# Another order of VectorE's and ScalarE's work around the paired down-projection products of a ConvFFN

**Profile.** One profiled execution on the slowest core, in us unless ns is written; L12 is line 12 of the kernel. 1 busy time (PEld: TensorE's weight loads), 2 busy tenths in 40 slices (PEclk: granted clock), 3 DMA queues, 4 the chain that ended last, 5 costly groups with the idle time before them and its releaser, 6 DMA issues.

```text
span 2794.5 us, 47277 instructions
## 1 busy us (share of the span) xinstructions
PE 2598.3 (93%) x18583; PEld 1855.9 (66%) x18583; DVE 1776.1 (64%) x2600; ACT 1101.4 (39%) x1601; POOL 729.5 (26%) x729
## 2 busy tenths in 40 slices
PE   5888888899787789999999999999999999999997
PEld 2666666665565556677668668666666686677675
DVE  8255444505899855786686678533347686775687
ACT  4664746331677743332332334211133333332332
POOL 0312303113345400332342332011102232332321
PEclk9999999999999989999999999999999999999998
DMA  3312222355000021111112111111111111111112
GB/s 128 89 58 67 75 67 81 122 183 173 3 1 1 1 108 51 45 49 58 53 41 68 51 53 53 59 53 52 46 53 46 49 57 53 53 39 61 55 49 84
DMA packets 118132, 173.73 MB, mean 62 GB/s; under 512 B 17505, under 2 KB 86482, under 8 KB 117586
## 3 DMA queue, kind: packets, MB, share of 16 engines
q1 hardware_dynamic: 97218, 150.90, 16.3%
q0 software_dynamic: 3792, 12.58, 1.3%
q10 hardware_dynamic: 16960, 8.16, 1.0%
HBM read 161.47 MB, written 14.30 MB: 63 GB/s over the span
## 4 chain that ended last, share of the span: by engine, by line
PE 69%; DVE 14%; SPq 6%; issue 5%; ACT 4%; DMA 1%; POOL 1%; ACTq 0%; DVEq 0%; POOLq 0%
PE PS L2184 48%; PE PS L2647 12%; ACT xT L1014 2%; SPq L675 2%; DVE R L1750 2%; SPq L678 2%; PE PS L2217 1%; DVE R L1729 1%; PE PS L2285 1%; SPq L590 1%; SPq L595 1%; PE PS L2514 1%; PE PS L2452 1%; DVE R L1552 1%; PE PS L2529 1%
## 5 line engine op out<-in xcount | busy, mean ns | idle before, releaser
L2184 PE MATMUL PS<-hT,R 128*128 128x344 f16 x9864 | 1444.1, 309 | 1.0 <-ACT R L1120 0.6
L2184 PEld LDWEIGHTS PS<-hT,R 128*128 128x128 f16 x9864 | 964.8, 98 | 476.4 <-ACT R L1120 2.1
L645 ACT ACTIVATE R<-W 128x1024 f16<-128x1024 f32 x158 | 166.3, 1053 | 668.8 <-PE PS L2184 640.1
L2647 PE MATMUL PS<-R 128*128 128x258 f16 x3360 | 372.9, 273 | 2.3 <-DVE xT L1942 2.2
L2647 PEld LDWEIGHTS PS<-R 128*128 128x128 f16 x3360 | 325.8, 97 | 48.8 <-DVE xT L1942 4.0
L651 DVE SCALAR_TENSOR_TENSOR R<-W,R 128x1024 f16<-128x1024 f32 x158 | 224.6, 1422 | 206.3 <-ACT R L645 205.7
L1896 DVE SCALAR_TENSOR_TENSOR R<-R 128x1024 f32<-128x1024 f32 x192 | 265.3, 1382 | 18.3 <-ACT R L1294 12.8
L914 POOL COPY R<-R 128x2 f32<-128x2 f32 x88 | 92.5, 1051 | 624.0 <-DVE R L2067 624.0
L2067 DVE SCALAR_TENSOR_TENSOR R<-PS,R 128x1032 f32<-128x1032 f32 x88 | 108.2, 1230 | 218.8 <-PE PS L2184 218.7
L922 POOL TENSOR_TENSOR R<-R 128x516 f16<-128x516 f32 (+2 forms) x82 | 185.5, 2275 | 231.0 <-ACT R L1305 231.0
L2184 PE MATMUL PS<-R 128*128 128x344 f16 x1368 | 202.9, 311 | 6.5 <-DVE R L651 2.9
(11 more groups left out here) (320 smaller groups left out, 3045.7 us busy)
## 6 DMA issues: line engine op xcount, KB each, us to landing
W<-wk SPq DMA_DIRECT2D x154, 512.0 KB, 3.2
xT<-cmp_t SPq DMA_DIRECT2D x256, 64.0 KB, 1.8
xT<-x SPq DMA_DIRECT2D x16, 516.0 KB, 7.3
W<-wdn SPq DMA_DIRECT2D x16, 512.0 KB, 3.6
W<-wdn SPq DMA_DIRECT2D x16, 384.0 KB, 3.1
W<-wdn SPq DMA_DIRECT2D x16, 320.0 KB, 2.9
o_y<-hT SPq DMA_DIRECT2D x6, 688.0 KB, 3.4
o_win_s<-state_win POOLq DMA_DIRECT2D x1, 4088.0 KB, 24.1
```

Of the source, the lines that this page charges most:

```text
L645: act.activation(to[:, n, 0, :], W[:, n, :], ACT.Copy, scale=UNIT).then_inc(wh_here, 1)
L2184: ins = pe.matmul(wide(u)[:, m, :], weights[half], src[:, other, m * TW:(m + 1) * TW], start=(first and half == other == 0), stop=(last an ...
L2647: ins = pe.matmul(out[:, m, :], WB[:, n, half, q * P:(q + 1) * P], rows[:, other, m * HW:(m + 1) * HW], start=(n in (0, 1, 4) and q == hal ...
```

**Timings so far.**

- median of 3 runs: 2792.25 us (2791.72 to 2796.18)
- the profiled execution: 2796.18 us, span 2794.5 us
- PE busy: 2598.3 us (93% of the span), mean granted clock 0.974
- DVE busy: 1776.1 us (64%)
- ACT busy: 1101.4 us (39%)
- POOL busy: 729.5 us (26%)
- pair products on PE (L2647): 3360 matmuls, 372.9 us busy
- idle time of PE ahead of L2647: 2.3 us

**Reference program.**

```python
D_MODEL = 1024; SEQ = 1024; DEC_BATCH = 8; CONV_W = 3; D_FF = 2816

def causal_dwconv(u, buf, w):
    t = u.shape[1]
    ext = jnp.concatenate([buf.astype(u.dtype), u], axis=1)
    y = ext[:, 0:t] * w[0]
    for j in range(1, CONV_W):
        y = y + ext[:, j:j + t] * w[j]
    return y, ext[:, t:]

def conv_ffn(h, w_up, conv_w, w_down, buf):
    u, new_buf = causal_dwconv(h @ w_up, buf, conv_w)
    a, g = jnp.split(u, 2, axis=-1)
    return (jax.nn.silu(a) * g) @ w_down, new_buf
...
xp = xp + conv_ffn(rmsnorm(xp, norm_ffn), ffn_up, ffn_conv, ffn_down, buf)
```

**Change tried.** The order of work changes on ACT and DVE; what is computed, and the lists of PE, POOL and SP, stay. Four things move:

- For the tile before the last of parts 0 and 1, DVE does low halves 3 to 6 of the first pair right after that tile's taps. Before, they came after the drain of the last tile (at the head of the first pair's turn).
- The last tile's first tap on ACT comes ahead of the first pair's copy of product 0 (`E1`). Before, it came behind it. Its two taps on DVE and the gating product (`gated`) are done in the first pair's turn, behind reads 1, 2 and 3; before, they were spread over the first two turns.
- In the turns of all later pairs DVE does the sums and low halves for the next pair in between the reads, from read 1 on: each low half after the read that follows its product. Before, they started after read 4, and most stood after read 6. The first pair's turn keeps the old order.
- In the turns of part 2, and where an up tile follows, the f16 split of the next weights comes earlier, and the two norm rows (`row`, `row_low`) are put between them.

```diff
@@ ACT, pair_turn @@
                 act.activation(two(E1), accumulator(part, 0), ACT.Copy, scale=1 / UNIT).then_inc(e1_here, 1)
                 if part < 2 and j == 0:
-                    first_tap(layer, BORDER[part])
-                if part < 2 and j == 1:
                     hidden_high(layer, BORDER[part] // 2)
...
                 if part == 2 and j:
                     act.wait_ge(product_read, 6 * s)
                     row(2 * j - 2, 2 * j - 1, norm)
+                if after[0] == "pair":
+                    blocks_high(layer, after, range(1))
+                else:
+                    split_high(act, STEP[layer, after])
+                if part == 2 and j:
                     row(2 * j - 1, 2 * j, norm)
                 if after[0] == "pair":
-                    blocks_high(layer, after, range(BLOCKS))
-                else:
-                    split_high(act, STEP[layer, after])
-                if after[0] != "pair" and second is not None:
+                    blocks_high(layer, after, range(1, BLOCKS))
+                elif second is not None:
                     split_high(act, STEP[layer, second])
@@ ACT, ffn: an up tile @@
-                    if after[0] != "pair":
-                        first_tap(layer, k)
+                    act.wait_ge(zm_here, layer * KF + h)
+                    if n and h % 2 == 0:
+                        act.wait_ge(z_here, 4 * (layer * KH + h // 2))
+                    act.wait_ge(u_here, tiles + k + 1)
+                    act.activation(Y[n], U[n][:, 2:2 + TT], ACT.Copy, scale=FW[:, k, 2:3]).then_inc(ps_free[(u + k) % 2], 1)
@@ DVE, pair_turn @@
-                held = BORDER[part] if part < 2 and j < 2 else None
+                held = BORDER[part] if part < 2 and j == 0 else None
                 if held is not None:
                     old, weight = (lambda r: FS[:, held, r, :]), (lambda r: FW[:, held, r:r + 1])
-                if part < 2 and j == 0:
-                    blocks_low(layer, item, range(3, BLOCKS))
+                    h = held // 2
                 dve.wait_ge(e1_added, 3 * s + 1)
                 read(1, t, 1, 1)
-                if part == 2 and j:
-                    row_low(2 * j - 2, 2 * j - 1, norm)
+                if held is not None:
+                    tap(1, Y[1], U[1], old, weight)
+                if j == 0:
+                    pass
+                elif after[0] == "pair":
+                    sums(layer, after, range(3))
+                    blocks_low(layer, after, range(1))
+                else:
+                    split_low(dve, STEP[layer, after])
                 read(2, t, 0, 0)
+                if held is not None:
+                    tap(0, Y[1], U[1], old, weight)
+                if j and after[0] == "pair":
+                    blocks_low(layer, after, range(1, 2))
...
-                if held is not None:
-                    if j == 0:
-                        wait_emptied(dve, PLAN[f"up{layer}"][0] + held)
-                    tap(1 - j, Y[1], U[1], old, weight)
                 dve.wait_ge(e1_added, 3 * s + 2)
                 read(3, t + 1, 1, 1)
                 if part == 2 and j:
-                    row_low(2 * j - 1, 2 * j, norm)
-                if held is not None and j:
-                    gated(layer, held // 2)
+                    row_low(2 * j - 2, 2 * j - 1, norm)
+                if held is not None:
+                    gated(layer, h)
+                if j == 0:
+                    pass
+                elif after[0] == "pair":
+                    blocks_low(layer, after, range(2, 3))
+                    sums(layer, after, range(3, 4))
+                elif second is not None:
+                    split_low(dve, STEP[layer, second])
                 dve.wait_ge(product_read, 6 * s + 3)
                 read(4, t + 1, 1, 2)
-                if after[0] == "pair":
+                if j == 0:
                     sums(layer, after, range(3))
                     blocks_low(layer, after, range(1))
-                else:
-                    split_low(dve, STEP[layer, after])
+                elif after[0] == "pair":
+                    blocks_low(layer, after, range(3, 5))
+                if part == 2 and j:
+                    square_added(2 * j, norm)
                 dve.wait_ge(e1_added, 3 * s + 3)
                 read(5, t + 1, 0, 1)
+                if after[0] == "pair":
+                    blocks_low(layer, after, range(5, 6) if j else range(1, 2))
                 if part == 2 and j:
-                    square_added(2 * j, norm)
-                if after[0] == "pair":
-                    blocks_low(layer, after, range(1, 2))
+                    row_low(2 * j - 1, 2 * j, norm)
                 read(6, t, 1, 2)
-                if after[0] == "pair":
+                if j == 0:
                     blocks_low(layer, after, range(2, 3))
                     sums(layer, after, range(3, 4))
                     blocks_low(layer, after, range(3, BLOCKS))
-                elif second is not None:
-                    split_low(dve, STEP[layer, second])
+                elif after[0] == "pair":
+                    blocks_low(layer, after, range(6, 7))
@@ DVE, ffn: an up tile @@
+                    wait_emptied(dve, u + k)
+                    dve.wait_ge(u_here, tiles + k + 1)
                     if after[0] == "pair":
                         continue
-                    wait_emptied(dve, u + k)
-                    dve.wait_ge(u_here, tiles + k + 1)
                     taps(Y[n], U[n], lambda r: FS[:, k, r, :], lambda r: FW[:, k, r:r + 1], None if n else y_here)
+                    if after[0] == "up" and second[0] == "pair":
+                        blocks_low(layer, second, range(3, BLOCKS))
```

More of the change, by code:

```diff
@@ L1285, in row @@
                 act.activation(SQ[idx % 2], xT[:, k, :], ACT.Square).then_inc(sq_here, 1)
[L1287 to L1294, removed]
             def hidden_high(layer, h):
```

**Estimate beforehand.** TensorE was taken as the bound; border 11 us, second turn 1 and norm rows 1, less a gain of 1, made +12 us, about 2804 us. Range: 8 in 10 between 2795 and 2812 us.

**Outcome.** The edit cost 1.4% of the run time.

The changed kernel takes 2832.6 us (median of 4 runs, 2830.02 to 2837.42), against 2793.4 us for the kernel before in the same comparison: +39.2 us, ratio 1.0141, 95% interval 1.0124 to 1.0158.

What follows compares the result with a forecast made beforehand.

Steps and rivals of the forecast that it cites:

- E1: ScalarE's copy of product 0 at the first pair of parts 0 and 1: ready about 7.1 us after products start, in part 0.
- the border: First pair of parts 0 and 1: TensorE waits for late E1, net 2.5 to 3 us, 11 us over four places.
- the second turn: Turn after the first: sums ahead of reads 2 and 3 wait for weights; up to 0.5 us four times, 1 us.
- The direction: Whole kernel: slower, chance 0.84, by 12 us; 0.10 within 0.2%, 0.06 faster.
- the bound: Pair groups: TensorE is busy throughout, so time freed on VectorE gains at most 1 to 3 us.
- the norm rows of part 2: Part 2: norm rows standing between the reads may cost 1 us more.

**Why the prediction missed: right about the border, wrong about the second turn, and nothing on the clock.**

The prediction said: slower by 12 us, to 2804 us, at most 2812; measured were 2832.6 us, +39.2. The direction and the bound were right; two of the steps behind the size were not.

In the terms of this kernel, a pair of output tiles takes seven block products on TensorE, and the work of the other engines beside it is its turn. E1 is ScalarE's copy of product 0, which product 2 waits for; reads are VectorE's, and product 5 waits for read 3. The border is the turn of the first pair of parts 0 and 1, in which the last up tile is still finished.

- **What bounds the kernel.** It said that TensorE is busy throughout in these stretches, so freed time on VectorE is worth next to nothing. That held: no group of pairs became shorter, and the up tiles between the groups kept their 168.0 us.
- **The border.** It said that E1 would wait for the first tap, the drain and four low halves, and that TensorE would stand 3.0 us for it, net 2.5 to 3 us at each of four places, 11 us. The trace shows 2.57, 2.62, 2.56 and 2.62 us, 10.4 us, and about 1.2 us more ahead of product 5 in part 0 of layer 0, where both taps now stand before read 3 (in layer 1 a stretch of slow clock took up that time). The four low halves took 1.9 us, not 2.2, and part 1 waited no longer than part 0, so the size was slightly over for the wait itself. With only ScalarE's order put back, E1 ahead of the tap, the kernel took 2825.5 us, +26.9 in place of +39.2: the waits at the border fell from 10.4 to 4.6 us (the rest is VectorE's order, for with that put back as well it was the old 0.7 us in part 0 and nothing in part 1), and what had made them was that ScalarE, with product 0 ready, stood 4.40 us waiting for the drain. The Trainium skill, page "TensorE: Matmul & The Clock Gate", section "Architectural detail: the array is 16× 32×32, not 1× 128×128", calls ScalarE and VectorE strict first-in, first-out; the trace agrees, since the ready copy did not get past the waiting tap.
- **The second turn, the step that failed first.** It gave the sums that now stand ahead of reads 2 and 3 at most 0.5 us at four places, 1 us in all, and the norm rows of part 2 1 us. Measured: 1.8 to 2.7 us at six places, 13.0 us. The mechanism was named, its size was not. It took the arrival from a row in which ScalarE starts on the first weight tile, almost 9 us into the pair; but the sums need both tiles, and in the changed kernel the second let them go 2.02 us after ScalarE had started on the first (1492.95 and 1494.97 us in layer 0, part 1). These 2.02 us are nearly all of the 2.13 us by which product 5 was late there: had the sums gone with the first tile, read 3 would have ended at about 1497.4 us, just when product 5 was due (1497.34), as the prediction had it. And part 2 has the same wait (2.60 and 2.70 us), which the prediction had not counted; the norm rows cost little or nothing: with the second turn put back and the norm rows left in their new places, the part 2 group was as long as before in layer 1 (57.17 us), and in layer 0 it was 1.2 us longer by a wait behind the split of the next stage's weights, not behind a norm row.
- **The clock, a step left out.** It priced a wait by its length. In six of ten cases TensorE ran at 1.2 GHz (granted clock 0.5) for some 3.5 us right behind the wait, 10.1 us in all, of which one stretch of 1.7 us fell into time that TensorE would have waited; the kernel before had no such stretch in its pair groups. The Trainium skill, page "TensorE: Matmul & The Clock Gate", section "What's actually happening", says that the clock gate sets the clock by how busy TensorE has been of late, between two levels; the trace agrees, in the windows with 0.52 and 0.63 behind the wait of 2.13 us and 1.00 after them.

**The main cause**, outright: the new order puts work that waits ahead of work that TensorE waits for, on engines that take their lists in order. On VectorE it is the sums for the next pair ahead of reads 2 and 3, while the weights are still on their way; on ScalarE the first tap of the last tile ahead of E1. Three runs show the first. With reads 2 and 3 put ahead of the sums in the second turn, and nothing else, the kernel took 2815.1 us: +17.2 against the kernel before and not +39.2, with the weights as late as ever. With the weights of the fourth pair held back in the third turn, the third turns, which had waited 0.20 us at most, waited 1.62 to 2.21 us, though the time (+43.3 us) stays within the noise of the changed kernel's. With the old order in the second turn the wait moved into the third (1.87 to 3.22 us), since the old order frees the weight tiles late (in the changed kernel the loads are issued 5.6 us into the pair for the second turn, behind a turn in the old order, and 1.6 us for the third); so that kernel was still 26.3 us over. What remained when the early sums were out of all turns was +19.5 us: the border, and in the last turn of part 0 a wait of 2.0 to 2.4 us for the split of the next up tile, moved up in the same way; the changed kernel has no such wait, as its turn before frees the weights early. The border and the turns don't add up exactly, as the slow clock stretches fall differently from kernel to kernel (between 3 and 10 us of them in the six groups).

It stays open why some waits of 1.8 to 2.6 us were followed by the half clock and others of the same length were not. Which of the operations of the border costs the 1.2 us ahead of product 5 was not tried.

**What to carry to other kernels.**

Before an operation is moved up in an engine's list, look at what it waits for in the stage where it lands, and ask which reads or copies that a saturated engine needs then stand behind it; work that waits for a load goes behind them. Take the arrival of the last buffer that the operation needs from the trace, not that of the first. And a wait of two microseconds on a TensorE that was busy throughout has been worth up to almost twice its length, as the clock can fall behind it (1.98 us of wait and 1.7 us of clock), and no more than its length where the clock held or the lost time fell into another wait.

**What the runs showed of the hardware that was not expected.**

- Behind waits of 1.98 us and more TensorE ran at the 1.2 GHz level for some 3.5 us, in which it lost about 1.7 us (the two windows of 0.52 and 0.63 lack 0.96 and 0.74 us); over the six groups of the changed kernel this was 10.1 us. It did not happen behind each: waits of 2.57 and 2.62 us had none. And it cost nothing where another wait followed: in part 0 the group was 62.51 us long with such a stretch and without.
- An operation of VectorE on 8 columns, the second half of a tap, took 1.23 us in place of 0.22 us while GpSimd was adding E1: four of the 192 in the changed kernel, one at each border, and none in the kernel before. The timeline of the kernel after:

```profile
1232.27 0.22 DVE L1892 SCALAR_TENSOR_TENSOR R<-R 128x8 f32<-128x8 f32 x1
...
1238.80 4.73 POOL L906 TENSOR_TENSOR xT<-xT,R 128x516 f32<-128x516 f32 x3 [1.33 <-ACT R L1305]
...
1242.32 1.23 DVE L1892 SCALAR_TENSOR_TENSOR R<-R 128x8 f32<-128x8 f32 x1
```

The Trainium skill, page "SBUF — State Buffer", section "SBUF: two separate sides", describes a pair of ports that VectorE and GpSimd share as an exclusive lock, for a VectorE operation with two SBUF inputs against a GpSimd operation that reads SBUF. The trace fits it: both are of that kind here, and the operation ends at 1243.55 us, 0.02 us after the last of the three additions. That this 1 us reached TensorE is likely, as read 3 came 1.2 us late in that turn, but no run took it away.
